# Turning attention outputs by transposing transfers, and spreading the first head's projections over its attention steps

## What was changed

The `turn` leaves TensorE and VectorE. SyncE issues a transposing transfer from the scaled tile to the operand of `w_o`, with a semaphore for each query tile. The scaled tiles have four buffers, one for each query tile, and `even` waits for the transfer of the same tile of the head before. Of head 0's pieces only those of tile 0 stand ahead of the attention; those of tiles 1, 2 and 3 are put at fixed steps of head 0. The pieces of head 1 begin at step 9, at a closer spacing, with its rotary pieces last. The sixth group of the last latent normalisation is put right after tile 0's pieces.

```diff
--- before.py
+++ after.py
@@ -130,7 +130,7 @@
                     bk.take("mb" if st[1][0] in ("lq", "lk") else "nb", ("norm", st[1]))
             elif kind in ("unit", "oc", "up", "down", "lat", "kr", "krj"):
                 bk.take("mb", st)
-            elif kind in ("qx", "qn", "kn", "qp", "vh", "turn"):
+            elif kind in ("qx", "qn", "kn", "qp", "vh"):
                 bk.take(ring["main"], st)
             elif kind == "score":
                 bk.take("s", st)
@@ -286,33 +286,42 @@
         pair, out = (hd + 1) // 2, []
         for tt in range(NTT):
             some = [(kind, hd, tt) for kind in ("qn", "kn", "vh")]
-            if hd == 0:
-                some = [("qx", 0, tt)] + some[:2] + [("qp", 0, tt)] + some[2:]
-            elif pair < NHEAD // 2 and tt // 2 == (hd + 1) % 2:
+            if pair < NHEAD // 2 and tt // 2 == (hd + 1) % 2:
                 some = [("qx", pair, tt)] + some[:2] + [("qp", pair, tt)] + some[2:]
             out += some
+        if hd == 1:
+            out.sort(key=lambda p: p[0] in ("qx", "qp"))
         if hd + 2 < NHEAD:
             out.append(("wa", "uq", hd + 2))
         if hd in (0, 2):
             out.append(("wa", "qr", hd // 2 + 2))
         return out
 
+    def first_pieces(tt):
+        return [(kind, 0, tt) for kind in ("qx", "qn", "kn", "qp", "vh")]
+
     put(("blank", 0))
-    for i, p in enumerate(head_pieces(0)):
+    for i, p in enumerate(first_pieces(0)):
         put(p)
         fill(lat, i)
+    put(*lat[5])
     put(("blank", 1))
+    first = {}
+    for tt, slots in ((1, (0, 0, 1, 1, 4)), (2, (6, 7, 13, 8, 15)), (3, (17, 18, 25, 20, 27))):
+        for i, p in zip(slots, first_pieces(tt)):
+            first.setdefault(i, []).append(p)
+    first[28] = [("wa", "uq", 2), ("wa", "qr", 2)]
     blocks = [(hd, qt, kb) for hd in range(NHEAD) for qt in range(NTT) for kb in range(4 * qt + 4)]
     ring["main"] = "m7"
     look = 2
-    pieces, turns = [], []
+    pieces = []
     for j in range(look):
         put(("score",) + blocks[j])
     for i, (hd, qt, kb) in enumerate(blocks):
         if qt == 0 and kb == 0:
             put(*pieces)
             pieces = head_pieces(hd + 1) if hd + 1 < NHEAD else []
-            start, n_pieces = i, len(pieces)
+            start, n_pieces = i if hd else 9, len(pieces)
             if hd == NHEAD - 1:
                 put(*[("wo", oc) for oc in range(8)])
                 put(*[("wup", 1, j) for j in range(3)])
@@ -321,17 +330,16 @@
                 put(*pieces)
                 pieces = []
             put(("score",) + blocks[i + look])
-        if pieces and (i - start) * n_pieces >= (n_pieces - len(pieces)) * 37:
+        if hd == 0:
+            put(*first.get(i, ()))
+        if pieces and (i - start) * n_pieces >= (n_pieces - len(pieces)) * (37 if hd else 28):
             put(pieces.pop(0))
         put(("pv", hd, qt, kb))
-        if turns and i >= turns[0][0]:
-            put(turns.pop(0)[1])
         if kb == 4 * qt + 1:
             put(("even", hd, qt, 0))
         elif kb == 4 * qt + 3:
             put(("even", hd, qt, 1))
-            turns.append((i + 2, ("turn", hd, qt)))
-    put(*[st for _, st in turns])
+            put(("turn", hd, qt))
 
     proj_stage("w_o", "n3")
     ffn(1, False, opened(("n3", 3)))
@@ -420,6 +428,7 @@
         cos_moved = [signal("cos_moved_%d" % t) for t in range(NTT)]
         kr_moved = signal("kr_moved")
         wo_in = [signal("wo_in_%d" % i) for i in range(8)]
+        turned = [signal("turned_%d" % i) for i in range(NTT)]
         out_done = signal("out_done")
 
         def ccol(i):
@@ -522,7 +531,7 @@
 
         def flat_out(hd, qt, qb=0, n=4):
 
-            return E.at(8 * K + ((hd * NTT + qt) % 2) * K + qb * 256, n * 128)
+            return E.at((8, 9, 14, 15)[qt] * K + qb * 256, n * 128)
 
         def pt(i):
             return E.at(i * K, TT)
@@ -613,7 +622,7 @@
                             pe.wait_ge(*dve_done.at(("z", k, tt)))
                         else:
                             src = As(k, tt)
-                            pe.wait_ge(*dve_done.at(("read", ("turn", k, tt))))
+                            pe.wait_ge(*turned[tt].at((k, tt)))
                         ins = q.matmul(bank(st), wv[:, k, :], src, start=(k == 0), stop=(k == 7))
                     ins.then_inc(*pe_done.up(st))
                 elif kind == "up":
@@ -727,14 +736,6 @@
                         else:
                             ins = q.matmul(bank(o, lo, lo + 129), p, values(hd)[:, kb, 0:129], start=False,
                                            stop=(qb % 2 == 1 and kb == 4 * qt + qb))
-                    ins.then_inc(*pe_done.up(st))
-                elif kind == "turn":
-                    _, hd, qt = st
-                    bank_free(st)
-                    for qb in range(4):
-                        pe.wait_ge(*dve_done.at(("read", ("o", hd, qt, qb // 2))))
-                        ins = q.matmul(bank(st, qb * 128, (qb + 1) * 128), flat_out(hd, qt, qb, 1), ident,
-                                       start=True, stop=True)
                     ins.then_inc(*pe_done.up(st))
 
         def scalar(q):
@@ -970,6 +971,8 @@
                 elif kind == "krj":
                     evict(st, kr(st[1], 64), 64)
                 elif kind == "blank":
+                    if st[1]:
+                        dve.wait_ge(*dve_done.at(("sc", ("lk", 3), 1)))
                     q.memset(values(st[1])[:, :, 128:129], 1.0).then_inc(*dve_done.up(st + ("ones",)))
                     if st[1] == 0:
                         q.memset(B.at(2 * HSLOT, VW), 0.0).then_inc(*dve_done.up("zero block"))
@@ -1006,8 +1009,8 @@
                     o = ("o", hd, qt, half)
                     n = hd * NTT + qt
                     inv = hal.at(((2 * n + half) % 4) * 8, 2, F32)
-                    if n >= 2:
-                        dve.wait_ge(*pe_done.at(("turn", (n - 2) // NTT, (n - 2) % NTT)))
+                    if hd:
+                        dve.wait_ge(*turned[qt].at((hd - 1, qt)))
                     dve.wait_ge(*pe_done.at(("pv", hd, qt, 4 * qt + 2 * half + 1)))
                     q.reciprocal(out=inv, in_=bank(o, 128, 258)[:, ::129]).then_inc(*dve_done.up(("inv", hd, qt, half)))
                     dve.wait_ge(*dve_done.at(("inv", hd, qt, half)))
@@ -1016,10 +1019,6 @@
                                               in0=bank(o, i * 129, i * 129 + 128), scalar1=inv[:, i:i + 1],
                                               scalar2=None, op0=ALU.mult)
                     ins.then_inc(*dve_done.up(("read", o)))
-                elif kind == "turn":
-                    if st[1] >= 6:
-                        dve.wait_ge(*dve_done.at(("read", ("qx", 3, 3))))
-                    evict(st, As(*st[1:]))
 
         def gpsimd(q):
             pool = Engine(q)
@@ -1142,6 +1141,14 @@
                     sp.wait_ge(*dve_done.at(("read", st)))
                     q.dma_start(out=W1.at(0, S, BF16, 64, 128), in_=W2.at(8 * K, S, BF16, 0, 64)).then_inc(
                         *kr_moved.up("kr", 16))
+                elif kind == "turn":
+                    _, hd, qt = st
+                    for half in range(2):
+                        sp.wait_ge(*dve_done.at(("read", ("o", hd, qt, half))))
+                    if hd >= 6:
+                        sp.wait_ge(*dve_done.at(("read", ("qx", 3, 3))))
+                    q.dma_start_transpose(out=As(hd, qt).rearrange("p (b n) -> p b n", b=4),
+                                          in_=flat_out(hd, qt)).then_inc(*turned[qt].up((hd, qt), 16))
                 elif kind == "store":
                     tt = st[1]
                     sp.wait_ge(*dve_done.at(("sc", ("n4", tt), 7)))
```

## What the kernel has to compute

```python
def shared_kv(h, ...):
    hn = rms_norm(h, kv_in_norm)
    c_kv = rms_norm(hn @ w_dkv, kv_latent_norm)
    k_rope = rope(hn @ w_kr, positions)                     # shared over heads
    k_nope = (c_kv @ w_uk).reshape(b, s, N_HEADS, QK_NOPE)
    v = (c_kv @ w_uv).reshape(b, s, N_HEADS, V_HEAD)
...
def mla_attention(h, ...):
    c_q = rms_norm(h @ w_dq, q_latent_norm)
    q = (c_q @ w_uq).reshape(b, s, N_HEADS, QK_NOPE + QK_ROPE)
    q_nope, q_rope = q[..., :QK_NOPE], rope(q[..., QK_NOPE:], positions)
...
    sc = (qn . k_nope + qr . k_rope) * scale                # 8 heads, keys of the query's 64-chunk and before
    p = softmax(where(mask, sc, -1e30))
    o = (p . v).reshape(b, s, N_HEADS * V_HEAD)
    return o @ w_o
```

## Baseline

| | before |
|---|---|
| median time | 1606.6 us |
| profiled execution, its own time | 1604.59 us |
| its span, slowest core | 1603.1 us |
| TensorE busy | 1542.7 us, 96% |
| VectorE busy | 1117.1 us, 70% |
| ScalarE busy | 564.8 us, 35% |
| busy in 850 to 1000 us (attention): TensorE, VectorE, ScalarE | 148.27, 93.40, 98.87 us |
| 792 to 796 us: TensorE busy, VectorE busy, granted clock | 1.48, 4.00 us, 0.96 |
| 796 to 800 us: the same | 2.95, 4.00 us, 0.62 |

### Profiler output for the unedited kernel

The page is one execution under the profiler, slowest core; times in us unless marked ns, Lnnn a source line. Parts: engine busy times, 40 slices in busy tenths (PEclk is TensorE's granted clock), DMA queues, the critical chain, the costliest instruction groups (busy, mean ns, idle before and its releaser), DMA issues.

```text
span 1603.1 us, 23801 instructions; the slowest of 8 cores (1599.1 to 1603.1 us)
## 1 busy us (share of the span) xinstructions
PE 1542.7 (96%) x8216; PEld 740.8 (46%) x8216; DVE 1117.1 (70%) x1907; ACT 564.8 (35%) x1013; POOL 86.3 (5%) x117
## 2 busy tenths in 40 slices
PE   4999999999999999999899999999999999999996
PEld 1444444444444444444366666644334444444442
DVE  2786656787778987776666566446677777777777
ACT  2211123322222222254556666743332222222243
POOL 0000000030300000000000000100000000000000
PEclk9999999999999999999999999999999999999998
DMA  9621313231313131202100000320421313131105
GB/s 183 165 40 20 59 40 54 40 73 27 53 27 60 33 54 21 39 1 34 37 9 7 4 4 4 50 44 11 69 29 25 53 27 53 27 53 27 27 1 210
DMA packets 30052, 71.91 MB, mean 45 GB/s; under 512 B 2096, under 2 KB 3888, under 8 KB 28912
## 3 DMA queue, kind: packets, MB, share of 16 engines
q0 software_dynamic: 25600, 47.45, 18.4%
q1 hardware_dynamic: 4336, 22.94, 4.2%
HBM read 107.61 MB, written 8.39 MB: 72 GB/s over the span
## 4 chain that ended last, share of the span: by engine, by line
PE 87%; DVE 6%; DMA 3%; issue 2%; ACT 1%; DVEq 0%; SPq 0%; ACTq 0%; POOLq 0%
PE ps L626 32%; PE ps L641 18%; PE ps L600 9%; PE ps L617 7%; PE ps L728 4%; PE ps L710 4%; PE ps L712 4%; PE ps L656 3%; PE ps L589 2%; PE ps L677 2%; DMA sb_W<-w_in 2%; DMA sb_h<-xT 1%; DVE sb_B L929 1%; DVE sb_E L918 1%; PE ps L695 1%
## 5 line engine op out<-in xcount | busy, mean ns | idle before, releaser
L626 PE MATMUL ps<-sb_A,sb_W 128*128 128x512 bf16 x2816 | 635.6, 380 | 5.7 <-DVE sb_A L865 3.3
L626 PEld LDWEIGHTS ps<-sb_A,sb_W 128*128 128x128 bf16 x2816 | 274.4, 98 | 345.0 <-issue 20.0
L641 PE MATMUL ps<-sb_B,sb_W 128*128 128x512 bf16 x1408 | 330.2, 379 | 3.7 <-DVE sb_B L929 3.7
L847 DVE TENSOR_TENSOR sb_h<-ps,sb_h 128x512 f32<-128x512 f32 x384 | 258.8, 687 | 67.5 <-PE ps L617 47.7
L789 ACT ACTIVATE sb_E<-sb_E,sb_cst 128x512 f32<-128x512 f32 x176 | 127.1, 722 | 421.2 <-DVE sb_E L921 421.1
L641 PEld LDWEIGHTS ps<-sb_B,sb_W 128*128 128x128 bf16 x1408 | 137.5, 98 | 170.7 <-issue 5.6
L915 DVE TENSOR_SCALAR sb_E<-sb_Dg,sb_cst 128x512 f32<-128x512 f32 x176 | 86.4, 491 | 155.3 <-ACT sb_Dg L785 155.1
L600 PE MATMUL ps<-sb_A,sb_W 128*128 128x512 bf16 x768 | 172.0, 386 | 10.3 <-DMA sb_W<-w_in 10.3
L785 ACT COPY sb_Dg<-ps 128x512 f32<-128x512 f32 x176 | 102.2, 581 | 174.8 <-PE ps L626 174.6
L918 DVE SCALAR_TENSOR_TENSOR sb_E<-sb_Dg,sb_cst,sb_E 128x512 f32<-128x512 f32 x176 | 132.5, 753 | 19.5 <-DVE sb_E L915 1.4
L921 DVE SCALAR_TENSOR_TENSOR sb_E<-sb_Dg,sb_cst,sb_E 128x512 f32<-128x512 f32 x176 | 132.8, 754 | 18.7 <-DVE sb_E L918 0.5
(11 more groups left out here) (94 smaller groups left out, 1069.4 us busy)
## 6 DMA issues: line engine op xcount, KB each, us to landing
sb_W<-w_up POOLq DMA_DIRECT2D x44, 512.0 KB, 5.3
sb_W<-w_down POOLq DMA_DIRECT2D x10, 1024.0 KB, 10.1
sb_W<-w_in POOLq DMA_DIRECT2D x8, 768.0 KB, 9.4
sb_h<-xT SPq DMA_DIRECT2D x3, 2048.0 KB, 12.0
outT<-sb_h SPq DMA_DIRECT2D x3, 2048.0 KB, 6.3
sb_h<-xT SPq DMA_DIRECT2D x4, 512.0 KB, 9.5
sb_W<-w_out POOLq DMA_DIRECT2D x1, 2048.0 KB, 15.2
sb_W<-w_o POOLq DMA_DIRECT2D x8, 256.0 KB, 9.1
```

The lines of the kernel that those rows point to most:

```text
L626: ins = q.matmul(bank(st), wv[:, k, half, :], As(k, tt), start=(k == 0), stop=(k == 7))
L641: ins = q.matmul(bank(st), dn_slot(gi)[:, j - GROUPS[gi][0], oc * 128:(oc + 1) * 128], ab(j, tt), start=((gi, j) == todo[0]), stop=((gi, j ...
L847: q.tensor_tensor(out=H(oc, tt), in0=bank(product), in1=H(oc, tt), op=ALU.add).then_inc(*dve_done.up(("read", product)))
```

## Timing with the edit

The kernel now needs 0.66% less time.

The changed kernel takes 1595.91 us in the median against 1606.84 us before, ratio 0.9934 with a 95% interval of 0.992 to 0.9947: about 10.6 us less by the ratio. The ratio leaves out executions in which the cores of one die were granted a lower clock (one of the four before, at 1706.94 us), the medians contain them. The profiled execution's span is 1594.8 us on its slowest core (1603.1 before).

What follows compares the result with a forecast made beforehand. TensorE was taken as the bound, busy through nearly all of the attention. The turns' 10.5 us plus 3 us from head 0's projections gave 13.5 us off about 1606, so 1593 us, range 1586 to 1602.

Steps and rivals of the forecast that it cites:

- the turns' matmuls: In the attention, the four matmuls of a turn take TensorE 0.22 us; thirty-two turns are 7.1 us won.
- the spread of head 0's projections: At head 0, TensorE's 7.1 us of rotary waits plus about 1 us of clock, less 4 to 5 us: about 3 won.
- The turns' evictions: In the attention, 32 evictions on VectorE, about 22 us, go too but are off the path.
- The turns' waits: Before turns, TensorE waited 2.8 and 0.6 us for VectorE's scaled outputs; these 3.4 us go with the turns.
- What holds tile 1: In head 0, five latent scalings and five products on VectorE precede tile 1's first score; 4 to 5 us of waits.
- The clock: At head 0's start the granted clock fell to 0.62 in 796 to 800, about 1 us more to win.
- The transfers: 128 KB per turn on SyncE's queue should stay hidden; if 12 us each, the time is about 1740 us.

## Looking back

### Why the prediction was right, and where it was not

The prediction gave 1593 us with a range of 1586 to 1602; 1595.9 us was measured, 10.6 us off by the ratio instead of 13.5. The main cause of the gain is that the turns' matmuls left TensorE, which bounds the attention: put back alone, they took 7.2 us of the 9.2 us that the attention and the projections before it had won. The second half of the change, the spread of head 0's projections, won nothing and gave 1.5 us back, possibly up to 2.8. "The stretch" below is the time from the last latent product to the last product with the values, mean of the eight cores; between two kernels 1 us of it can be the clock alone, so the difference of the fastest cores stands beside it.

- **The turns' matmuls, forecast at 7.1 us.** Right. With four matmuls per turn put back on constants, whose result nobody reads, the stretch grew by 7.2 us (260.5 to 267.8; fastest cores 7.8).
- **The turns' evictions, forecast at nothing.** Right but for about 1 us. With 32 VectorE passes of 0.68 us put back the stretch grew by 0.6 us (fastest cores 1.0), and the ratio to the kernel before (0.9949, interval 0.9931 to 0.9966) can't be told from that of the whole change.
- **The turns' waits, forecast at 3.4 us.** Right in kind. With the transfers alone and head 0's projections as before the kernel took 1592.2 us against 1605.8, ratio 0.9919, and these waits were gone: 10.5 us in the stretch, where the matmuls' 7.2 to 7.8 us and 2.2 us of the waits make 9.4 to 10.0 (the last turn's 1.2 us of waits lie behind it; what makes the rest stays open), and 1.5 us behind it, where the output projection began 0.85 us after the last products with the values began and no longer 2.4. In the whole change that last 1.5 us is lost again.
- **The spread of head 0's projections, forecast to win 3 us.** This step failed. Alone it gives a ratio of 1.0013 (0.9989 to 1.0036), and the stretch grows by 1.1 us (269.8 to 270.8; fastest cores 0.6); on top of the transfers by 1.3 us (259.2 to 260.5; fastest cores 0.5). The prediction said that tiles 2 and 3 would hide and that tile 1 would leave 4 to 5 us of waits. On five of the eight cores TensorE waits 8.1 to 8.2 us instead, against 5.8 to 7.4 us with all the pieces ahead: 2.0 us for tile 0's rotary product, which has nothing beside it any more, 1.1 us for the first score, 2.6 us and 1.0 us for tile 1, 0.2 and 0.9 us where head 1's rotary pieces now follow each other directly, and 0.3 us for a product of the values. On the other three it waits 5.4 to 6.9 us, and part of the time runs at the lower clock. The matmuls that were moved cost TensorE as much between the steps as ahead of them, since it is bound there: against the transfers alone the attention itself became 14.7 us longer (238.2 to 252.9 from the first score to the last product with the values), and the part ahead of the first score 13.4 us shorter (21.0 to 7.6).
- **What holds tile 1.** The prediction blamed VectorE's five latent scalings ahead of tile 1's products. With these scalings behind tile 1's products the stretch fell by 1.6 us only (fastest cores 0.8), because VectorE then waited 2.29 us for tile 1's rotary query. The rest is put down to a chain of dependences: the pieces are issued two steps before the score that needs them. That a larger distance would free the rest was not tried.
- **The clock.** The drop at the start of head 0 was counted as about 1 us to be won. It stayed: on core 7 the granted clock was 0.53 and 0.62 in two slices of 4 us behind an idle half slice, where before it was 0.62 in one. Where it falls is worth 1.5 us of the stretch: 259.3 us where it covers the wait for tile 1, some 260.9 where it comes behind that wait.
- **A cost that the prediction did not see.** Taking 15 pieces out of the six-bank ring moved its position, and the first group of the output projection waited 1.5 us for a bank of the last scaled tile. With the ring turned by three places the wait went (2.37 to 0.85 us) and the ratio was 0.9919 (0.9906 to 0.9932), the same as with the transfers alone.
- **The transfers.** Forecast to stay hidden, by plain transfers of twice the size at 9.1 us; right. They landed 2.5 us after issue in the median, and nothing waited for one.

That the time came out 3 us from the forecast is in part luck: the turns brought 12 us (10.5 + 1.5) where 10.5 were forecast, and the spread cost 1.5 to 2.8 us where 3 were to be won. The range would have held without the spread's 3 us too, since 1606 less 10.5 is 1595.5.

The part behind the stretch differs between the kernels' runs by up to 3.7 us (547.8 to 551.5 us) without any edit there but the bank, so differences of 1 or 2 us between kernels can't be read from the whole times, and those of up to 1 us not from the means of the stretch either. What makes the part behind it vary stays open.

### What to carry to other kernels

Where TensorE bounds a stage, work that another unit can do is worth about what it occupies there, read from the start of the next instruction (0.22 us a turn; 0.23 to 0.25 measured) and not from its own span (0.39 us). Spreading work over such a stage won nothing here, since no wait was removed, so list first the chain of products that the next step still needs. The Trainium skill recommends TensorE for a 128x128 transpose where PSUM will do as the destination, and a transposing transfer otherwise (VectorE: DVE Perf Modes, Rules for kernel authors). This case agrees: the operand was wanted in SBUF, a whole stage later, TensorE was the bound, and the transfers were the better way by 13 us with the transfers alone. After any change of the order look at what banks the first products of the next stage get: three places in a ring cost 1.5 us here.

### What the runs showed of the hardware

A transposing transfer beside weight loads took much longer than one by itself. The same line of the changed kernel, us from issue to landing (least, median, most), first in 800 to 1010 us, then in 1010 to 1030 us, where the loads for the next stage begin (at 1019.9 us):

```profile
DMA to landing us min/median/max: 2.4/2.5/3.8
```

```profile
DMA to landing us min/median/max: 2.4/15.7/17.9
```

In 1000 to 1040 us the DMA engines were busy for 0.51 of the time against 0.13 in 850 to 1000 us (0.29 and 0.03 in the kernel before). No plain transfer of this size ran beside these loads, so it stays open whether transposing has a part in it. With four buffers, one head of about 31 us apart, 17.9 us stay hidden; whether two buffers would have shown them was not tried.
